# GpSimd makes the low half of each weight chunk with two subtractions of 512 columns instead of one of 1024

**Profile.** How to read it: one execution, slowest core, us unless ns; L and a number is a source line. 1 busy time by engine, 2 the same in 40 slices (tenths; PEclk the granted TensorE clock), 3 DMA queues, 4 the chain that set the end, 5 groups by cost and what they waited for, 6 DMA issues and landing times.

```text
span 2540.9 us, 34046 instructions
## 1 busy us (share of the span) xinstructions
PE 2465.2 (97%) x11830; PEld 2060.4 (81%) x11830; DVE 1339.2 (53%) x2094; ACT 807.1 (32%) x1754; POOL 1796.5 (71%) x1582
## 2 busy tenths in 40 slices
PE   9999999999999999999999899999999999999997
PEld 7878878888888788888888777888878887788886
DVE  7778755665038656663177855333125455543312
ACT  3377742111028631110156533111015563311101
POOL 7867776666668776666699987666666668766664
PEclk9999999999999999999999999999999999999999
DMA  4300012322321123323222212222222221222332
GB/s 145 116 26 26 26 58 91 99 94 96 100 88 62 42 92 99 99 92 102 91 75 67 67 59 83 92 98 99 93 82 76 68 76 58 83 99 92 98 100 75
DMA packets 58117, 208.61 MB, mean 82 GB/s; under 512 B 6496, under 2 KB 6752, under 8 KB 58016
## 3 DMA queue, kind: packets, MB, share of 16 engines
q1 hardware_dynamic: 57744, 206.88, 24.8%
q10 hardware_dynamic: 272, 0.39, 0.0%
HBM read 205.09 MB, written 2.16 MB: 82 GB/s over the span
## 4 chain that ended last, share of the span: by engine, by line
PE 78%; DVE 8%; POOL 6%; ACT 5%; issue 2%; DMA 1%; ACTq 0%; DVEq 0%; SPq 0%; POOLq 0%
PE PS L903 24%; PE PS L905 24%; PE PS L904 24%; POOL WL L626 2%; ACT GP L1877 1%; POOL WH L624 1%; DVE GTL L2676 1%; DVE PC L2875 1%; PE PS L1140 1%; PE PS L1347 1%; DMA raw<-stream 1%; ACT MP L2103 1%; ACT GTH L1905 1%; PE PS L1155 1%; DVE NM L2617 1%
## 5 line engine op out<-in xcount | busy, mean ns | idle before, releaser
L626 POOL TENSOR_TENSOR WL<-raw,WH 128x1024 fp32r<-128x1024 f32 x380 | 923.2, 2429 | 31.7
L903 PE MATMUL PS<-HH,WH 128*128 128x512 f32 x2240 | 885.1, 395 | 21.5 <-DVE HL L2440 9.2
L905 PE MATMUL PS<-HH,WL 128*128 128x512 f32 x2240 | 875.9, 391 | 0.0
L904 PE MATMUL PS<-HL,WH 128*128 128x512 f32 x2240 | 875.3, 391 | 0.0
L903 PEld LDWEIGHTS PS<-HH,WH 128*128 128x128 f32 x2240 | 422.8, 189 | 117.0 <-issue 17.2
L905 PEld LDWEIGHTS PS<-HH,WL 128*128 128x128 f32 x2240 | 422.3, 189 | 89.4
L904 PEld LDWEIGHTS PS<-HL,WH 128*128 128x128 f32 x2240 | 422.9, 189 | 85.6 <-issue 1.0
L623 POOL TENSOR_TENSOR WH<-raw,SC 128x32 fp32r<-128x32 f32 x380 | 112.9, 297 | 486.4 <-DMA raw<-stream 471.2
L624 POOL TENSOR_SCALAR WH<-raw 128x992 fp32r<-128x992 f32 x380 | 409.1, 1077 | 0.0
L903 PE MATMUL PS<-GH,WH 128*128 (+1 forms) x688 | 268.4, 390 | 0.0
L905 PE MATMUL PS<-GH,WL 128*128 (+1 forms) x688 | 267.6, 389 | 0.0
(11 more groups left out here) (400 smaller groups left out, 3507.4 us busy)
## 6 DMA issues: line engine op xcount, KB each, us to landing
raw<-stream SPq DMA_DIRECT2D x380, 512.0 KB, 3.6
X<-x SPq DMA_DIRECT2D x4, 512.0 KB, 5.0
out<-X SPq DMA_DIRECT2D x8, 256.0 KB, 2.1
PR<-params SPq DMA_DIRECT2D x1, 536.0 KB, 8.6
spare_raw_nsa<-stream SPq DMA_DIRECT2D x1, 512.0 KB, 3.7
spare_raw_swa<-stream SPq DMA_DIRECT2D x1, 512.0 KB, 4.4
spare_raw_diff<-stream SPq DMA_DIRECT2D x1, 512.0 KB, 4.6
spare_raw_fox<-stream SPq DMA_DIRECT2D x1, 512.0 KB, 4.5
```

What stands on the lines that cost most here:

```text
L626: pool.tensor_tensor(WL[:, w], raw[:, w], hi.bitcast(F32), ALU.subtract).then_inc(chunk_split, 1)
L903: pe.matmul(to, h, his[k], start=start and k == 0, stop=False)
L904: pe.matmul(to, h, los[k], start=False, stop=False)
L905: last = pe.matmul(to, l, his[k], start=False, stop=stop and k == n_k - 1)
```

**Starting point.**

| what | value |
|---|---|
| median of 3 runs | 2543.8 us |
| the 3 runs | 2546.45, 2543.80, 2543.22 us |
| span of the profiled execution, first to last instruction | 2540.9 us |
| that span against the median | 2.9 us below it |
| PE busy | 2465.2 us, 97% |
| POOL busy | 1796.5 us, 71% |
| DVE busy | 1339.2 us, 53% |
| ACT busy | 807.1 us, 32% |
| mean DMA rate | 82 GB/s |

**Reference program.**

```python
for i in range(DEPTH):                 # first block: nsa, swa
    h = rms_norm(x, norm_mix[i])
    x = x + nsa_mixer(h, ...)          # or swa_mixer
    h = rms_norm(x, norm_ffn[i])
    x = x + conv_ffn(h, ffn_w_gu[i], ffn_conv_w[i], ffn_conv_b[i], ffn_w_down[i])
```

```python
q, k, v = jnp.split(x @ w_qkv, 3, axis=-1)                    # diff, in the second block
a = (p[:, :, 0] - lam * p[:, :, 1]).astype(v.dtype)
h = layer_norm(DEEPNORM_ALPHA * h + y, ln1_g[i], ln1_b[i])    # y: the mixer's output
```

**Change tried.** The subtraction of `split_one` becomes two: the first makes columns 0 to 511 of `WL`, the second columns 512 to 1023. There is no wait between them, and only the second signals `chunk_split`, so TensorE still gets the chunk as a whole. The wait on `chunk_hi` stays ahead of both. Nothing else in the program is touched; the four spare chunks (`split_spare`, L637) keep their single subtraction.

```diff
                 pool.wait_ge(chunk_hi, i * SLOTS + (c + 1))
-                pool.tensor_tensor(WL[:, w], raw[:, w], hi.bitcast(F32), ALU.subtract
+                pool.tensor_tensor(WL[:, w, 0:CW // 2], raw[:, w, 0:CW // 2], hi[:, 0:CW // 2].bitcast(F32), ALU.subtract)
+                pool.tensor_tensor(WL[:, w, CW // 2:], raw[:, w, CW // 2:], hi[:, CW // 2:].bitcast(F32), ALU.subtract
                                    ).then_inc(chunk_split, 1)
```

**Outcome.** Run time stayed within half a per cent, up by 0.29%.

| kernel | median us | runs |
|---|---|---|
| before | 2543.7 | 6, 2543.09 to 2546.45 |
| changed | 2551.34 | 6, 2550.14 to 2552.51 |

The ratio is 1.0029 with a 95% interval of 1.0019 to 1.0040: the change makes the kernel slower by 7.6 us, 5 to 10 by the interval. That is just inside the stated range of 2544.0 to 2551.5 us, and past the 0.2% line, where 2547.7 us had been forecast.

A forecast was written before the change was run, and what follows sets the result against it. TensorE bounds most of the kernel, GpSimd's queue the diff stretch; 2.5 (diff) + 0.5 (late splits) + 1.4 (seams) - 0.5 (relief) = 3.9 us on 2543.8 gave 2547.7 us, range 2544.0 to 2551.5 us.

The forecast's parts named there:

- The place: Feed-forward, nsa, swa and fox turns pay nothing; diff's 21 splits and one late split after each attention stage pay.
- rival of a free second operation: All splits: halves join without a seam, time stays within some tenths of 2544.3 us; chance 0.13.
- that of VectorE as the bound: Diff: L2813's wait sets a unit's length, the seam gives back up to 1.2 us in each of seven, 2539.3 us; chance 0.05.
- The seam that isn't given back in diff: Diff: L693 stays at 1.75 us, each of seven units pays 0.45 us more, 2550.9 us; chance 0.15.
- the whole fixed price of 0.21 us: Each split pays what an almost empty operation takes, 25 cost 5.3 us, time 2550.0 us; chance 0.10.
- the two slower rivals: Whole fixed price per split, 2550.0 us, chance 0.10; seam not given back in diff, 2550.9 us, chance 0.15.
- 2.5 + 0.5 + 1.4 - 0.5 = 3.9 us: Diff's splits, four late splits after attention stages, three seams letting VectorE in, less VectorE's relief ahead of fox.
- The price of a split: Each split in two halves takes GpSimd 0.12 us more, read from start to start.
- the estimate worked out from the figure in the Trainium skill: All splits: 4497 ns for 2048 columns makes cutting one in two cost 0.30 us, time 2552.2 us.
- The seam: VectorE enters between halves, delaying chunk_split 0.45 us after swa, diff and fox, 1.4 us; net zero in diff's units.
- After each of the four attention stages TensorE waits once for a split that came late: At four places one late split is paid, 4 x 0.12 = 0.5 us.
- The relief ahead of fox: Ahead of fox the seam frees VectorE's L2327 1.2 us sooner, of which TensorE can use 0.5 us.

The follow-up runs named there:

- e5: Against the kernel before, every chunk's subtraction as two operations of 32 and 992 columns: 2551.16 us, +6.1 us.
- e6: Against the kernel before, every chunk's subtraction as two operations of 992 and 32 columns: 2550.72 us, +5.7 us.
- e7: Against the kernel before, every chunk's subtraction as four operations of 256 columns: 2572.17 us, +27.1 us, ratio 1.0106.
- e1: Against the kernel before, two halves only for chunks split within the diff stage: 2545.56 us, +2.5 us.
- e2: Against the kernel before, two halves only for chunks split during the four output projections: 2546.63 us, +3.6 us.
- r1: The change itself measured once more in a second session, against the kernel before: 2551.01 us, +6.0 us, ratio 1.0027.

**Why the prediction was right, and where it was too small.**

**The place** was right. The loss is in diff and at the output projections; the feed-forward loops hide it, and the 261 splits there cost nothing. The rival of a free second operation is out (e5, e6, e7), that of VectorE as the bound too: VectorE's busy time fell by 70 us and the kernel got slower. The seam that isn't given back in diff is out by the units, 25.1 us long where it wanted over 25.3 (24.63 + 0.42 + 0.45 = 25.5), and the whole fixed price of 0.21 us by the spacing of 0.14.

**The size** was too small. The forecast's own range ended at +5.9 us. The first comparison gave +7.6, which is nearer to the two slower rivals (+6.2 and +7.1) than to the forecast's +3.9; the total doesn't tell these three apart, the traces do. The sum of 2.5 + 0.5 + 1.4 - 0.5 = 3.9 us became 3.2 + 3.1 - 0 = 6.3 by the shift. Of the 2.4 us between them 0.7 are diff's, 1.2 the output projections', and 0.5 the relief that didn't come.

**The price of a split** was taken as 0.12 us and is 0.14: 2.50 against 2.36 us. The spacing was the right measure; by recorded lengths of single operations it would have been 0.18. By the estimate worked out from the figure in the Trainium skill (GPSIMD Engine Reference, Performance versus the Vector engine) it would have been 0.30, which no run shows. In diff 21 x 0.14 = 2.9 us, measured 3.2 by the shift, 2.8 by the mixes, 2.5 by e1's median, forecast 2.5.

**The seam** did what was foretold in diff and after diff. In diff it is given back within the queue: L627 1.74, L694 1.30 us. After diff's projection the subtraction takes 0.58 us longer, forecast 0.57. After fox TensorE's shift grows by 0.8 us there. After swa it didn't do it: L2333 is now issued at 884.25, before the subtraction and not within its first half, and the first wait gets 0.2 us shorter instead of 0.57 longer. In e2, whose swa stage is that of the kernel before, VectorE also arrives ahead of the subtraction (882.42 against 883.51 us), so this isn't the change's doing in the swa stage; what moves it isn't shown.

**The output projections as a whole** are the term that was too small: 0.5 + 1.4 = 1.9 us forecast, 3.1 by the shift. The step that failed is "After each of the four attention stages TensorE waits once for a split that came late". After nsa and swa there is a second place, three chunks on: the first product of the feed-forward part waits until two chunks are split (`first_two`), so it needs the fourth split after the one of the first wait. From the end of that one to the end of the fourth GpSimd took 360.95 to 377.31, which is 16.36 us; TensorE's three chunks took from 361.00 to 377.46, and it had no wait there:

```profile
374.59 2.72 POOL L626 TENSOR_TENSOR WL<-raw,WH 128x1024 fp32r<-128x1024 f32 x1
```

```profile
377.46 0.42 PE L903 MATMUL PS<-HH,WH 128*128 128x512 f32 x1
```

With the change GpSimd takes 363.75 to 380.89, 17.14 us. That is 0.78 more, of which 4 x 0.14 = 0.56 are the four splits:

```profile
362.48 1.27 POOL L627 TENSOR_TENSOR WL<-raw,WH 128x512 fp32r<-128x512 f32 x1
...
379.60 1.29 POOL L627 TENSOR_TENSOR WL<-raw,WH 128x512 fp32r<-128x512 f32 x1
```

```profile
380.99 0.47 PE L904 MATMUL PS<-HH,WH 128*128 128x512 f32 x1 [0.57 <-issue]
```

This matmul starts 0.1 us after the half's end, and the shift grows there by 0.7 us, by 0.1 at the first wait. After swa the shift grows by 0.8 us at the same product. So four splits between two waits are paid, not one. For nsa the forecast had 0.12 us and 0.9 were lost; for swa it had 0.57 and 0.6 to 0.8 were lost, near to it by luck, since the forecast 0.45 of a seam didn't come and a wait that wasn't forecast did. In e2 nsa's loss of 0.9 us falls on the first wait and none on the second: where it falls changes from kernel to kernel, its size less (0.7 to 1.2 us in the change, r1, e2, e5 and e6).

**The relief ahead of fox**, 0.5 us, didn't come. L2327 did get in at the seam, but L2332 behind it (L2333 now), which sums the squares, has two inputs in SBUF as well and was then held up by the second half; it had taken 0.68 us:

```profile
1894.33 1.45 DVE L2328 TENSOR_TENSOR WK<-WK,X 128x512 f32<-128x512 f32 x1
1895.70 1.78 DVE L2333 TENSOR_TENSOR WK<-WK 128x512 f32<-128x512 f32 x1
```

TensorE waited 0.53 us where it had waited 0.54. The wait moved on by one operation.

So the sum is 2.9 to 3.2 + 3.1 = 6.0 to 6.3 us, which is r1's +6.0. The first comparison's +7.6 has this inside its interval; what is left of it I take for the scatter between executions and haven't shown otherwise.

**What to carry to other kernels.**

An operation more on GpSimd costs 0.14 us here, whatever its width; count the operations of a queue only where that queue is the chain, and there count every one. Look also at the next place where the other engine needs several results at once: it can have no wait today and only 0.1 us to spare. Taking a small operation out of the queue everywhere outside the loops (108 splits, -6.9 us) was worth more than handing the result over in pieces at the output projections (28 splits, -1.3 us), and pieces without a signal of their own only cost. Cutting a long operation to let another engine in moves that engine's wait to its next operation, or to the one whose result it needs, so look two steps on before booking a gain: VectorE had 70 us less recorded here and nothing came of it.

**What the runs showed of the hardware.**

The price of one more operation is the same whether the pieces have 32, 256, 512 or 992 columns: 0.14 us from start to start, of a two-input subtraction at 2.36 us per 1024 columns. A VectorE operation with two SBUF inputs of 512 columns costs GpSimd's queue 0.45 us where it gets in between two operations that follow each other, between the halves (1.74 us instead of 1.29) or behind them (0.69 instead of 0.24). Where it runs in the pause ahead of a subtraction, it costs 0.3 us (2.70 instead of 2.40 at 358.25 us). So these two engines meet at more than semaphores.

Of two executions with the same pauses of TensorE one can lose its clock there and the other not. Between 140 and 160 us ten of the thirteen traces of this study have it at 1.2 GHz for 3.4 us: in four it falls at 144 or 145 us, across the pauses, and no time is lost; in six it falls between 152 and 158 us, across work, and in those that could be compared 1.4 to 1.6 us are lost; in three, the kernel before among them, it doesn't fall. The spans of two single executions can differ by that much for nothing that was changed, so they have to be compared stage by stage.
